# Requesting the experts' down weights from ScalarE's own DMA queue

## The edit

SyncE's load_expert no longer requests w4 and w5, but for the first tile and for overflow tiles. ScalarE requests those of tile t + 1 while it works on tile t: w4 between its gather and its mask copy, w5 after y_high. It waits for the freed slot, as SyncE did, and reads the expert's number itself. The slots, sizes and semaphores stay.

```diff
--- before.py
+++ after.py
@@ -438,11 +438,12 @@
                 sp.dma_start(W[:, 4 + n, :].rearrange("p (j d) -> p j d", j=2),
                              down_v[e][:, 2 * n:2 * n + 2, :]).then_inc(slot_in[f"w{4 + n}"], 16)
 
-            def load_expert(e, t, quarters=False):
+            def load_expert(e, t, quarters=False, down=False):
                 for n in range(4):
                     load_in(n, e, t, quarters)
-                for n in range(2):
-                    load_down(n, e, t)
+                if down:
+                    for n in range(2):
+                        load_down(n, e, t)
 
             for n in range(4):
                 load_in(n, 0, 0, True)
@@ -466,7 +467,7 @@
             with sp.Fori(0, OVER) as o:
                 with sp.If(o < n_over):
                     e = sp.value_load(plan_i[0:1, bass.ds(o + EXPERTS, 1)], min_val=0, max_val=EXPERTS - 1)
-                    load_expert(e, o + EXPERTS, True)
+                    load_expert(e, o + EXPERTS, True, True)
 
             for n in range(4):
                 h, c = n // 2, slice(n % 2 * (D // 2), (n % 2 + 1) * (D // 2))
@@ -798,7 +799,18 @@
                 act.wait_ge(gather_done, t + 1)
                 a.activation(hstok, pairL[:, :], ACT.Copy).then_inc(hstok_ready, 1)
 
+            def load_down(n, e, t):
+                act.wait_ge(slot_free[f"w{4 + n}"], before(f"w{4 + n}", "expert", t) + 1)
+                act.dma_start(W[:, 4 + n, :].rearrange("p (j d) -> p j d", j=2),
+                              down_v[e][:, 2 * n:2 * n + 2, :]).then_inc(slot_in[f"w{4 + n}"], 16)
+
             def tile(t, last=False, over=False):
+                if last:
+                    e = None
+                elif isinstance(t, int):
+                    e = t + 1
+                else:
+                    e = act.value_load(plan_i[0:1, bass.ds(t + 1, 1)], min_val=0, max_val=EXPERTS - 1)
                 if over:
                     gather_evac(t)
                 act.wait_ge(slot_free["w3"], before("w3", "expert", t) + 2)
@@ -808,13 +820,18 @@
                     .then_inc(sil_ready, 1)
                 if not last:
                     gather_evac(t + 1)
+                if e is not None:
+                    load_down(0, e, t + 1)
                 mask_evac(t)
                 y_high(t)
+                if e is not None:
+                    load_down(1, e, t + 1)
 
             gather_evac(0)
-            with act.Fori(0, EXPERTS - 1) as e:
+            tile(0)
+            act.wait_ge(plan_ready, 1)
+            with act.Fori(1, EXPERTS - 1) as e:
                 tile(e)
-            act.wait_ge(plan_ready, 1)
             n_over = act.value_load(plan_i[0:1, 40:41], min_val=0, max_val=OVER)
             tile(EXPERTS - 1, last=True)
             with act.Fori(0, OVER) as o:
```

## The computation

```python
# w_gate, w_up: 32 x 2048 x 512;  w_down: 32 x 512 x 2048;  t: 256 x 2048
def chunk(args):
    tc, cc = args                      # tokens, combine weights (zero where not routed)
    a = jnp.einsum('nd,edf->nef', tc, w_gate)
    u = jnp.einsum('nd,edf->nef', tc, w_up)
    act = jax.nn.silu(a) * u * cc[:, :, None]
    return jnp.einsum('nef,efd->nd', act, w_down)
...
x = x + g2 * _hier_moe(h, ...)
return _rmsnorm(x, g_norm_final)
```

## The kernel as it stood

| what | value |
|---|---|
| median of 3 runs | 1870.86 us |
| the profiled execution's own time | 1872.57 us |
| span of its trace | 1870.8 us |
| TensorE (PE) busy | 1752.5 us, 94% |
| VectorE (DVE) busy | 764.6 us, 41% |
| ScalarE (ACT) busy | 411.3 us, 22% |
| moved by DMA over the span | 627.97 MB, mean 336 GB/s |
| chain that ended last | PE 63%, DMA 29% |
| down requests (64 x 2 MB) | median 18.4 us from issue to landing |
| gate requests (60 x 2 MB) | median 16.3 us |
| up requests (60 x 2 MB) | median 20.7 us |

### One profiled run, no edit

One profiled execution on the slowest core, in us unless ns is written; L12 is line 12 of the kernel. 1 busy time (PEld: TensorE's weight loads), 2 busy tenths in 40 slices (PEclk: granted clock), 3 DMA queues, 4 the chain that ended last, 5 costly groups with the idle time before them and its releaser, 6 DMA issues.

```text
span 1870.8 us, 26110 instructions
## 1 busy us (share of the span) xinstructions
PE 1752.5 (94%) x9889; PEld 1061.9 (57%) x9889; DVE 764.6 (41%) x1438; ACT 411.3 (22%) x614; POOL 251.3 (13%) x125
## 2 busy tenths in 40 slices
PE   4589999999999999899799999999999999999995
PEld 0178888888899999799433333333333333333332
DVE  1033576676534433543553333333333333333334
ACT  1001111112332333333222122221212212122122
POOL 1000000000555555466000000000000000000000
PEclk8798999999999999899899999999999999999997
DMA  9986488778557775997799999999999999999994
GB/s 397 415 266 179 133 269 272 248 245 269 179 180 225 248 245 181 289 324 270 298 390 428 429 427 430 427 429 427 429 428 429 428 428 429 427 430 427 430 425 194
DMA packets 214259, 627.97 MB, mean 336 GB/s; under 512 B 8764, under 2 KB 184916, under 8 KB 185684
## 3 DMA queue, kind: packets, MB, share of 16 engines
q1 hardware_dynamic: 212272, 621.97, 86.2%
q10 hardware_dynamic: 1956, 5.60, 0.9%
HBM read 622.82 MB, written 2.10 MB: 334 GB/s over the span
## 4 chain that ended last, share of the span: by engine, by line
PE 63%; DMA 29%; DVE 4%; issue 1%; SPq 1%; ACT 0%; DVEq 0%; ACTq 0%
DMA weight_slots<-in_w_e_up 23%; PE bank_A L1212 16%; PE bank_A L854 12%; DMA weight_slots<-in_w_ada 6%; PE bank_L L1040 6%; PE bank_T L1195 5%; PE bank_A L1056 3%; PE bank_A L1057 3%; PE bank_A L1058 3%; PE bank_L L1158 2%; DVE ada_acc L1338 2%; PE bank_OM L1086 1%; PE bank_A L1097 1%; PE bank_T L1097 1%; PE bank_A L1098 1%
## 5 line engine op out<-in xcount | busy, mean ns | idle before, releaser
L1212 PE MATMUL bank_A<-weight_slots,region_m 128*64 128x512 f32 x2048 | 451.8, 594 | 15.9 <-DMA weight_slots<-in_w_e_up 14.5
L1212 PEld LDWEIGHTS bank_A<-weight_slots,region_m 128*64 128x64 f32 x2048 | 145.1, 137 | 302.0 <-issue 278.5
L854 PE MATMUL bank_A<-region_a,weight_slots 128*128 128x256 f32 (+1 forms) x1344 | 283.5, 372 | 2.3 <-DVE region_a L1370 2.2
L854 PEld LDWEIGHTS bank_A<-region_a,weight_slots 128*128 128x128 f32 x1344 | 249.9, 192 | 33.1 <-issue 6.6
L1195 PE MATMUL bank_T<-weight_slots,region_m 128*64 128x512 f32 x1024 | 232.3, 596 | 1.9 <-DVE region_m L1795 1.9
L1338 DVE SCALAR_TENSOR_TENSOR ada_acc<-weight_slots,c_T,ada_acc 128x256 f32<-128x256 f32 x360 | 188.7, 524 | 12.9
L1774 DVE TENSOR_TENSOR x_resid<-x_resid,bank_OM 128x512 f32<-128x512 f32 x126 | 81.0, 684 | 273.0 <-PE bank_OM L1182 273.0
L524 POOL TENSOR_TENSOR weights_low<-weight_slots,weights_high 128x1024 fp32r<-128x1024 f32 x64 | 159.7, 2506 | 194.6 <-ACT weights_high L678 192.8
L1056 PE MATMUL bank_A<-h_high,weights_high 128*128 128x256 f32 x512 | 148.7, 290 | 4.0 <-DVE h_low L1522 4.0
L1195 PEld LDWEIGHTS bank_T<-weight_slots,region_m 128*64 128x64 f32 x1024 | 70.7, 137 | 134.7 <-issue 132.6
L1058 PE MATMUL bank_A<-h_high,weights_low 128*128 128x256 f32 x512 | 145.9, 285 | 0.0
(11 more groups left out here) (317 smaller groups left out, 1873.6 us busy)
## 6 DMA issues: line engine op xcount, KB each, us to landing
weight_slots<-in_w_e_down SPq DMA_DIRECT2D x64, 2048.0 KB, 18.4
weight_slots<-in_w_e_gate SPq DMA_DIRECT2D x60, 2048.0 KB, 16.3
weight_slots<-in_w_e_up SPq DMA_DIRECT2D x60, 2048.0 KB, 20.7
weight_slots<-in_w_ada SPq DMA_DIRECT2D x48, 2048.0 KB, 11.5
weight_slots<-in_w_in SPq DMA_DIRECT2D x38, 2048.0 KB, 13.6
weight_slots<-in_w_o SPq DMA_DIRECT2D x8, 2048.0 KB, 9.4
weight_slots<-in_w_a_up SPq DMA_DIRECT2D x16, 512.0 KB, 4.4
weight_slots<-in_w_b_out SPq DMA_DIRECT2D x8, 1024.0 KB, 8.0
```

The costliest lines, as they stand in the source:

```text
L854: last = mm(bank[name][:, t0:S], w[:, k, j * P:(j + 1) * P], hT[:, k, t0:], start=(k == 0), stop=(k == KC - 1))
L1212: return [mm(A0[g * TILE:(g + 1) * TILE, :], hsel[:, ks % HC, ks // HC, :], w[:, g], start=(ks == 0), stop=(ks == KC - 1), skip_group_chec ...
```

## Timing with the edit

The kernel needs nearly the same time, 0.48% more.

The changed kernel took 1881.18 us (median of 4 runs, 1878.66 to 1884.6) against 1870.9 us before: 10.3 us more, ratio 1.0048, 95% interval 1.0035 to 1.006. Forecast were 1877.0 us and a range of 1871.5 to 1881.5; the result lies 0.3 us inside its upper end.

The account below looks back on a forecast made before the run. The prediction took the expert stage's transfers, with DMA engines full at 429 GB/s, as the bound. It added 6.7 us of lag to 1870.9 for 1877.6, said 1877.0 us for an unequal share, range 1871.5 to 1881.5.

Parts of the forecast that it names:

- the overtaking: Expert stage: downs in their own queue no longer land behind their tile's gate and up slabs, delaying each second up slab.
- That the transfers set the pace and lose nothing: Expert stage: 16 DMA engines full at 429 GB/s, same bytes, the period stays 29.37 us.
- That the two queues share equally: Expert stage: the downs' own queue was expected to share the engines with SyncE's about equally.
- The lag of 6.7 us in the steady tiles: Downs, requested 13.4 us ahead of the second up slab's landing, take half, so TensorE runs 6.7 us behind.
- The step that failed: End of kernel: from the last wait, at 1801.73, no transfer is in the chain, so 6.7 us shows in full.
- The later second down request: Second down request comes after y_high, at 1237.5 instead of about 1235.5; that slab isn't needed for long.
- The rival: Two queues move over 429 GB/s, TensorE limits roughly 20 tiles, 0.8 us each: about 1857 us; over 0.2% faster 0.07.

## Review

### Why the prediction was right, and where it was short

The forecast was 1877.0 us, the result 1881.18. The direction held, and so did the overtaking that it rested on. The size was 6.1 us for a measured 10.3, and where the loss arises was only partly right. The result lies 0.3 us inside the range of 1871.5 to 1881.5: that it still fell in was luck, as two terms were missing from the sum.

**The main cause** is the order in which the weights arrive. With two queues the DMA engines take packets from both in turn, so the down slabs, which TensorE needs last in a tile, overtake gate and up slabs that it needs first. With the same waits and register reads on ScalarE, but every request back in SyncE's one queue, the kernel took 1872.53 us against 1872.15 (ratio 1.0001, 0.9992 to 1.0011): the whole 10.3 us is the second queue.

**That the transfers set the pace and lose nothing** held. From 1200 to 1400 us they ran at 429 GB/s in both kernels, a steady tile took 29.37 us in both, and the stream ended within 0.3 us of the same time: the rate fell off in 1840 to 1842 us before (41 GB/s) and in 1842 to 1844 after (29 GB/s), with 1.35 us of the difference from earlier stages.

**That the two queues share equally** held in the steady tiles (94 and 91 packets, 1.54 and 1.49 MB in 7 us). This agrees with the Trainium skill, DMA: Bandwidth & Descriptors, section "Queues, rings and completion order", which says that each engine round-robins between queue rows at packet granularity.

**The lag of 6.7 us in the steady tiles** (those whose period is 29.37 us), which gave the downs half of the time from their first request to the landing of the second up slab, was somewhat too large. With the last tile's downs back in SyncE's queue the last wait ended 5.8 us late; in the changed kernel 5.4 us late one tile ahead of the last such wait, 4.8 us at it. The sharing starts later than the request: behind a down request at 1178.36 us all 92 packets until 1181.4 were of SyncE's queue, and half of those 3 us is 1.5 us less of lag. TensorE began to wait at 1074.83, where before it was at 1214.46: five tiles earlier, not nine.

**The step that failed** is the end: that behind the wait for the second up slab of the last tile but one, at 1801.73, there is only engine work, so that the lag shows in full and nothing is added. The prediction read that from the chain of the kernel before. But the last tile's quarter loads are in the stream as well, and its downs overtake them too. Two terms were left out of the sum. First, TensorE waited 4.01 us for the last up quarter, which landed among the last bytes of the stream, where the kernel before had only down weights left. The share was not equal there: 223 down packets carried 3.39 MB while 225 of the quarter loads carried 1.70 MB. Second, behind that idle time the granted clock of TensorE was 0.73 over 2.9 us and 0.50, its low level (1.2 of 2.4 GHz), from 1846 to 1848, and 16 products took 5.35 us for some 3.55 (half of 7.09): 1.8 us. Together 4.8 + 4.0 + 1.8 = 10.6 us by the end of the products. Of this 1.1 us came back in the last combine, whose products began at the high clock (0.50 us for the first two, 0.80 in the kernel before), and what is left agrees with the 9.6 us by which the spans differ (10.9) without the 1.35 us of earlier stages.

**The terms don't add up tile by tile.** With only the last tile's two down slabs in ScalarE's queue the kernel took 1881.96 us against 1871.58, 10.4 us more, about as much as with all 62. There TensorE had next to no lag ahead of the last tile (0.1 us), waited 6.77 us for its third quarter, and ran 1.8 us slow behind it. What sets the end is where the last gate and up weights stand in the stream; a lag built up earlier is only another way to arrive at the same late place. With the last tile's pair back in SyncE's queue, and those of the other 30 tiles in ScalarE's, it was 7.5 us: 5.8 of lag and 1.7 of slow clock in the first down group, of which 1.1 came back in the last combine of the trace. Why the clock fell there isn't shown, so the 1.7 us are not surely owed to the change.

**The later second down request** was rightly given no price. It was forecast 2 us later and comes 1.3 us later. With both requests released from ScalarE's place in the order but made in SyncE's queue, it is as late and the kernel loses nothing (1872.53 us against 1872.15).

**The rival**, that two queues would move more than 429 GB/s, has no support: 429 in both. The Trainium skill, DMA: Bandwidth & Descriptors, section "Issuing engines are not separate DMA queues", says that transfers started by several engines run on the same 16 DMA engines and interleave. The trace agrees, with 101% of the 16 engines busy in both kernels.

Open is why single executions of the changed kernel lie between 1878.66 and 1884.6 us. The slow clock behind the last wait is a candidate, as it is worth 1.8 us where it strikes, but that isn't shown: only one of the four executions has a trace here.

### What to carry to other kernels

Where the DMA engines are full, the order of the requests in one queue is a schedule, and a second queue gives it up: what is needed last must stay behind what is needed first. Judge such a change by the last tile, where nothing behind absorbs a late slab, and look at the packet sizes of both queues: here the queue with packets of twice the size got two thirds of the bytes. A chain without transfers in the old profile doesn't show that transfers in that stretch are early by enough to be moved.

### What was unexpected of the hardware

- Two busy queues shared by number of packets, not by bytes: 223 to 225 packets but 66.7% to 33.7% of the engines (down slabs against quarter loads, changed kernel), and 239 to 246 packets with 66.4% to 34.3% where only the last pair was moved.
- The clock fell after short idle times in one run and not in another. Behind 1.85 us of idle time the first down group of the last tile took 5.35 us in both kernels with the last tile's downs on SyncE and the others on ScalarE, and 3.65 us in the kernel before, in the changed one and with all requests in SyncE's queue. Behind 3.85 us of idle time the last combine's first two products took 0.80 us in the kernel before and 0.50 in the changed one.
- Down requests that came 5.9 us later at the start of the stage, where the engines were not yet full, went with a stream of weights that ended 2.9 us later. From 1400 to 1800 us the same kernel moved 429 GB/s, as the kernel before did, so there the delay cost no bandwidth.
